# Fourier mixing of the sample tokens from a quarter of the spectrum, with mirrored copies

**Trace summary.** The page is one execution under the profiler, slowest core; times in us unless marked ns, Lnnn a source line. Parts: engine busy times, 40 slices in busy tenths (PEclk is TensorE's granted clock), DMA queues, the critical chain, the costliest instruction groups (busy, mean ns, idle before and its releaser), DMA issues.

```text
span 1444.1 us, 17878 instructions
## 1 busy us (share of the span) xinstructions
PE 1247.3 (86%) x6904; PEld 736.7 (51%) x6904; DVE 694.3 (48%) x1532; ACT 330.8 (23%) x669; POOL 259.1 (18%) x265
## 2 busy tenths in 40 slices
PE   3899998988998879999887989898899988898770
PEld 1456465445555434656443866544555544455440
DVE  3325375547345455464334277553744534344235
ACT  4411114410233111111113311442013411111112
POOL 4210110000101223333321007100000023323220
PEclk9899999999999999999999999999999999999995
DMA  9757530144406999999999550203550499999975
GB/s 349 276 183 252 192 102 12 59 135 160 177 30 241 378 352 415 392 409 382 374 415 358 199 204 22 91 30 95 211 233 30 175 378 418 417 417 418 417 310 224
DMA packets 74678, 358.56 MB, mean 248 GB/s; under 512 B 13325, under 2 KB 22411, under 8 KB 39400
## 3 DMA queue, kind: packets, MB, share of 16 engines
q1 hardware_dynamic: 59164, 324.39, 57.7%
q0 software_dynamic: 12704, 22.03, 4.2%
q10 hardware_dynamic: 2732, 11.08, 2.0%
HBM read 340.36 MB, written 31.23 MB: 257 GB/s over the span
## 4 chain that ended last, share of the span: by engine, by line
PE 60%; DMA 18%; DVE 13%; issue 3%; ACT 3%; SPq 2%; POOL 1%; ACTq 0%; POOLq 0%; DVEq 0%
PE ps L1325 9%; PE ps L1485 6%; PE ps L1500 6%; DMA hT<-in_exp_up 5%; PE ps L1247 5%; DMA work<-h_scratch,tabs 5%; PE ps L1208 3%; PE ps L1117 2%; PE ps L989 2%; PE ps L1179 2%; PE ps L1351 2%; PE ps L1154 2%; DMA ring<-in_exp_up 2%; PE ps L1042 1%; PE ps L1254 1%
## 5 line engine op out<-in xcount | busy, mean ns | idle before, releaser
L1485 PE MATMUL ps<-ring,work 128*64 128x256 f32 x1312 | 150.0, 381 | 7.9 <-DMA ring<-in_exp_up 7.9
L1325 PE MATMUL ps<-ring,yT 128*128 128x512 f32 x320 | 141.6, 595 | 0.0
L1485 PEld LDWEIGHTS ps<-ring,work 128*64 128x64 f32 x1312 | 96.6, 138 | 75.3 <-issue 31.5
L916 POOL DMA_INDIRECT y_scratch<-work,tabs x56 | 66.5, 1187 | 301.6 <-DVE work L2433 301.6
L911 POOL DMA_INDIRECT work<-h_scratch,tabs x60 | 62.2, 1037 | 273.4 <-DMA h_scratch<-work 248.6
L2114 DVE SCALAR_TENSOR_TENSOR work<-work,prmT 128x655 f32<-128x655 f32 x120 | 97.8, 894 | 0.0
L1325 PEld LDWEIGHTS ps<-ring,yT 128*128 128x128 f32 x320 | 59.2, 190 | 68.7 <-issue 68.6
L1247 PE MATMUL ps<-hT,ring 128*128 128x512 f32 x192 | 90.3, 614 | 1.1 <-DVE ring L2131 1.1
L1877 ACT ACTIVATE work<-ps 64x256 f32<-64x256 f32 x56 | 21.0, 375 | 283.3 <-PE ps L1485 283.2
L1485 PE MATMUL ps<-inv_s,work 128*64 128x256 f32 x304 | 68.9, 380 | 3.5 <-ACT work L1870 1.8
L1485 PE MATMUL ps<-mix_s,work 128*64 128x256 f32 x304 | 69.0, 380 | 0.0
(11 more groups left out here) (417 smaller groups left out, 2174.4 us busy)
## 6 DMA issues: line engine op xcount, KB each, us to landing
ring<-in_exp_gate SPq DMA_DIRECT2D x41, 1024.0 KB, 9.7
ring<-in_exp_up SPq DMA_DIRECT2D x41, 1024.0 KB, 13.0
ring<-in_ada_w SPq DMA_DIRECT2D x39, 1024.0 KB, 7.3
tables<-in_exp_down SPq DMA_DIRECT2D x25, 1024.0 KB, 13.1
ring<-in_exp_down SPq DMA_DIRECT2D x22, 1024.0 KB, 9.9
inv_s<-in_exp_gate SPq DMA_DIRECT2D x19, 1024.0 KB, 9.4
mix_s<-in_exp_up SPq DMA_DIRECT2D x19, 1024.0 KB, 12.3
ring<-in_w_in SPq DMA_DIRECT2D x16, 1024.0 KB, 9.3
```

The source lines that it names most:

```text
L916: pool.indirect_dma_start(Y_half, bass.IndirectOffsetOnAxis(ap=rows.bitcast(U32), axis=0), ye[:, s, :], None, bounds_check=2 * T * TOPK - ...
L1325: done = mm(ps[:, bank, :], yT[:, k, t * P:(t + 1) * P], wo[k // 2][:, k % 2, h * HALF:(h + 1) * HALF], start=(first and k == chunks[0]), ...
L1485: last = mm(ps[BR * q:BR * q + BR, 1, 0:FE], xe[:, s, kb, BR * h:BR * h + BR], w[q][:, k, :], start=(k == 0), stop=(k == KC - 1))
```

**Old kernel.**

- time, median of 3 runs: 1450.94 us (1447.18 to 1454.79)
- the profiled execution: 1446.13 us, its span 1444.1 us
- TensorE matmul busy: 86% of the span
- VectorE, ScalarE, GpSimd busy: 48%, 23%, 18%
- chain that ended last, by engine: PE 60%, DMA 18%, DVE 13%
- mean HBM traffic: 257 GB/s

**Reference program.**

```python
def fourier_mix(u):
    return jnp.fft.fft2(u.astype(jnp.float32), axes=(1, 2), norm='ortho').real.astype(u.dtype)
```

**Patch.** Frequencies 0 to 127 of cosine and sine are computed, with one further column for frequency 128: the cosine for even tokens and the sine for odd ones, since the other of each pair is zero. It takes the place of the sine's frequency 0, which is zero as well. The table has 256 columns in place of 512. Even and odd tokens' products share one bank and one eviction. GpSimd adds and subtracts 128 frequencies each (0 to 127 and 256 to 383), and sets to zero the two sine columns that are zero. ScalarE writes the other frequencies, after the eviction of k: per `c` and per cosine or sine one reversed copy of 2 x 127 columns, with the sign turned for the sine, and two copies of one column.

```diff
-    g = 2 * np.pi * (np.outer(split, half) % LS) / LS
-    c["mix_s"] = f(tile_rows(np.concatenate([np.cos(g), np.sin(g)], axis=1) / np.sqrt(LS * CH)))
+    g = 2 * np.pi * (np.outer(split, np.arange(P + 1)) % LS) / LS
+    middle = np.where(split[:, None] % 2 == 0, np.cos(g[:, P:]), np.sin(g[:, P:]))
+    c["mix_s"] = f(tile_rows(np.concatenate([np.cos(g[:, :P]), middle, np.sin(g[:, 1:P])], axis=1) / np.sqrt(LS * CH)))
...
-        feo = at(yflat, 0, 2, 2, 2, CH)
+        feo = at(yflat, 0, 2, 2, CH)
+        mix_h = at(mix_s[:, :, :].rearrange("p q t -> p (q t)"), 0, 4, CH)
...
GpSimd
                 pool.wait_ge(k_out, 32 * (l + 1))
+                pool.wait_ge(fo_ae, nth(l, fo_ae, 2))
+                even, odd = [feo[:, :, e, :].rearrange("p c (q f) -> p c q f", q=2) for e in range(2)]
                 for c in range(2):
-                    pool.wait_ge(fo_ae, nth(l, fo_ae, 2 * c + 2))
-                    pool.tensor_tensor(fA[:, c, :, 0:CH], feo[:, c, 0, :, :], feo[:, c, 1, :, :], ALU.add).then_inc(fo_ac, 1)
-                    pool.tensor_tensor(fA[:, c, :, CH:LS], feo[:, c, 0, :, :], feo[:, c, 1, :, :], ALU.subtract) \
-                        .then_inc(fo_ac, 1)
+                    pool.tensor_tensor(fA[:, c, :, 0:P], even[:, c, :, :], odd[:, c, :, :], ALU.add)
+                    last = pool.tensor_tensor(fA[:, c, :, CH:CH + P], even[:, c, :, :], odd[:, c, :, :], ALU.subtract)
+                last.then_inc(fo_ac, 1)
+                pool.wait_ge(fo_ac, nth(l, fo_ac, 1))
+                for c in range(2):
+                    last = pool.memset(fA[:, c, 1, 0:CH + 1:CH], 0.0)
+                last.then_inc(fo_ac, 1)
...
TensorE
                         for t in range(2):
-                            last = mm(ps[:, (6, 7, 0, 3)[2 * c + e], :], fX[:, 2 * e + t, c:CH:2], mix_s[:, 2 * e + t, :],
+                            last = mm(ps[:, 6 + c, e * CH:(e + 1) * CH], fX[:, 2 * e + t, c:CH:2], mix_h[:, 2 * e + t, :],
                                       start=(t == 0), stop=(t == 1))
-                        last.then_inc(fo_a, 1)
+                        if e:
+                            last.then_inc(fo_a, 1)
...
-                pe.wait_ge(fo_ac, nth(l, fo_ac, 4))
+                pe.wait_ge(fo_ac, nth(l, fo_ac, 3))
...
ScalarE
                 for c in range(2):
-                    for e in range(2):
-                        act.wait_ge(fo_a, nth(l, fo_a, 2 * c + e + 1))
-                        A(feo[:, c, e, :, :], ps[:, (6, 7, 0, 3)[2 * c + e], :].rearrange("p (q t) -> p q t", q=2), ACT.Copy) \
-                            .then_inc(fo_ae, 1)
+                    act.wait_ge(fo_a, nth(l, fo_a, 1 + c))
+                    A(feo[:, c, :, :], ps[:, 6 + c, :].rearrange("p (e f) -> p e f", e=2), ACT.Copy).then_inc(fo_ae, 1)
...
                 A(kraw[:, LS:T], ps[:, 2, P:2 * P], ACT.Copy).then_inc(at_ev, 1)
+
+                act.wait_ge(fo_ac, nth(l, fo_ac, 2))
+                for c in range(2):
+                    for q in range(2):
+                        sign = 1.0 - 2.0 * q
+                        waves = fA[:, c, q, 0:LS].rearrange("p (r f) -> p r f", r=2)
+                        A(waves[:, :, P + 1:CH], waves[:, ::-1, P - 1:0:-1], ACT.Copy, scale=sign)
+                        A(fA[:, c, q, P:P + 1], feo[:, c, q, P:P + 1], ACT.Copy)
+                        last = A(fA[:, c, q, CH + P:CH + P + 1], feo[:, c, q, P:P + 1], ACT.Copy, scale=sign)
+                last.then_inc(fo_ac, 1)
                 act.wait_ge(at_mm, nth(l, at_mm, 4))
                 A(vtok[:, 0:4, :], ps[:, 6, :].rearrange("p (t c) -> p t c", t=4), ACT.Copy).then_inc(at_ev, 1)
```

More of the change, by code:

```diff
@@ L485, in trunk @@
             (ln_mm, 1), (ln_ctr, 2), (ln_sq, 2), (ln_var, 1), (ln_rt, 2), (ln_out, 2), (ya_ok, 4),
-            (fo_x, 5), (fo_xe, 5), (fo_a, 6), (fo_ae, 6), (fo_ac, 4), (fo_be, 2), (fo_b, 2), (yc_ok, 2),
+            (fo_x, 5), (fo_xe, 5), (fo_a, 4), (fo_ae, 4), (fo_ac, 3), (fo_be, 2), (fo_b, 2), (yc_ok, 2),
             (at_mm, 5), (at_ev, 8), (at_rot, 64), (at_rope, 3), (kv_out, 32), (at_s, 20), (at_max, 5), (at_exp, 20),
@@ L668, in _ @@
                     in_unit(l, 1)
-                    for dst, name in ((mix_p, "mix_p"), (mix_c, "mix_c"), (mix_s, "mix_s")):
+                    for dst, name in ((mix_p, "mix_p"), (mix_c, "mix_c"), (mix_h, "mix_s")):
                         table(dst, name, tab_in)
@@ L674, in _ @@
                 if l > 0:
-                    table(mix_s, "mix_s", tab_in)
+                    table(mix_h, "mix_s", tab_in)
                     table(inv_s, "inv_s", tab_in)
@@ L695, in _ @@
                 out_unit(l, 0)
-                sp.wait_ge(fo_a, nth(l, fo_a, 4))
+                sp.wait_ge(fo_a, nth(l, fo_a, 2))
                 ada_piece(25 + 16 * l)
@@ L1201, in _ @@
                 wa = [wbuf(ATT_U + h, 4, 512) for h in range(2)]
-                pe.wait_ge(fo_ae, nth(l, fo_ae, 6))
+                pe.wait_ge(fo_ae, nth(l, fo_ae, 4))
                 for m, bank, col in ((0, 0, 0), (1, 1, 0), (2, 4, P)):
@@ L1733, in _ @@
                 for c in range(2):
-                    for e in range(2):
-                        act.wait_ge(fo_a, nth(l, fo_a, 2 * c + e + 1))
-                        A(feo[:, c, e, :, :], ps[:, (6, 7, 0, 3)[2 * c + e], :].rearrange("p (q t) -> p q t", q=2), ACT.Copy) \
-                            .then_inc(fo_ae, 1)
+                    act.wait_ge(fo_a, nth(l, fo_a, 1 + c))
+                    A(feo[:, c, :, :], ps[:, 6 + c, :].rearrange("p (e f) -> p e f", e=2), ACT.Copy).then_inc(fo_ae, 1)
                 for c in range(2):
-                    act.wait_ge(fo_a, nth(l, fo_a, 5 + c))
+                    act.wait_ge(fo_a, nth(l, fo_a, 3 + c))
                     A(fA[:, c, :, LS:T], ps[:, 1 + c, 0:CH].rearrange("p (q t) -> p q t", q=2), ACT.Copy) \
```

**After the run.** New time over old: 0.995, so faster.

| | kernel before | changed kernel |
|---|---|---|
| time on record, median of 4 runs each | 1451.81 us (1447.18 to 1454.79) | 1443.5 us (1442.96 to 1444.97) |
| ratio, with its 95% interval | | 0.995 (0.9926 to 0.9974) |
| the same kernels later: 29 and 12 runs | 1450.48 us (1445.59 to 1458.92) | 1448.14 us (1443.63 to 1454.37) |
| ratio, with its 95% interval | | 0.9987 (0.9967 to 1.0007) |
| profiled execution, its span | 1446.13 us, 1444.1 us | 1442.99 us, 1441.1 us |

The gain is small, and its size depends on how many runs one takes: 8.3 us in four runs each, 2.3 us in the later and larger set.

A forecast was written before the change was run, and what follows sets the result against it. The prediction took TensorE to bound the kernel where the change acts: 3.6 us gained in layer 1, less 0.3 for the mirrored copies, plus 1.3 in layer 0, make 4.6 us, so 1446.3 us, range 1439.5 to 1451.5.

The forecast's parts named there:

- Layer 1, 3.6 us less 0 to 0.5 lost: Layer 1's token transform on TensorE: 7.13 us of matmul passes become 3.5, gaining 3.6 us, with 0 to 0.5 us lost to mirrored copies.
- The copies fit behind the projections: Layer 1: GpSimd ends near 893.5, ScalarE's copies at 896.5, its next eviction moves from 900.34 to 896.7; 0 to 0.5 us lost.
- strongest way to the other side: Layer 1: GpSimd's work runs past the taps, copies delay the channel transform some 10 us, about 1459 us; slower by over 0.5%: 0.08.
- Layer 0, 1 to 1.8 us: Layer 0's token transforms, alternating with modulation pieces: TensorE waits for the last piece, so 1 to 1.8 of 3.6 us come through.
- The table is worth nothing: Loading of the token table: the change saves 0.5 MB where the prediction saw no wait on it, so no gain was counted.
- All of the lead reaches the end: After the Fourier group: what follows, even the transfer-bound experts, starts earlier by the whole 4.6 us.
- The size of the whole: Whole kernel: 4.6 us faster, 1446.3 us; chances 0.2 faster by over 0.5%, 0.72 within 0.5%, 0.08 slower by over 0.5%.

**Why the prediction was right, and where it missed.**

The change halves the columns of the token transform of a Fourier mixer and fills in the rest with mirrored copies. The forecast was 4.6 us faster, 1446.3 us.

**The main cause.** The time went down because TensorE, which bounds the kernel around the Fourier group in layer 1, has 3.4 us less to do there: the products took 3.71 us in place of 7.13, and the way from the first of them to the channel transform 42.62 us in place of 46.03. Doing every product twice in the changed kernel, with all else of the change left in, brought it back to 46.07 us and the kernel to 1451.57 us, over the 1450.48 us of the kernel before. Doing that in layer 1 alone gave 1451.58 us, in layer 0 alone 1448.99 us.

**Layer 1, 3.6 us less 0 to 0.5 lost.** Right: 3.4 us. The sixteen passes over 256 columns took 3.71 us, where 3.5 had been worked out from the projection's passes, and nothing was lost to the copies.

**The copies fit behind the projections.** Right, with more room than forecast. In layer 1 GpSimd's first add was forecast to be held until VectorE's convolution taps end, and it was: it took 27.16 us, and the like ones behind the taps 0.72. Forecast for what follows were 4 us of GpSimd and 3 us of ScalarE; it was 2.9 and 2.1 us, and ScalarE then stood idle for 2.50 us until TensorE had work for it. The forecast's strongest way to the other side, copies that hold up the channel transform, did not come. On this hold the Trainium skill (page "SBUF — State Buffer", section "Who interferes with whom") says that a VectorE instruction with two SBUF inputs contends with a GpSimd instruction that reads SBUF. The trace agrees: each tap multiplies one tensor in SBUF and adds another, the add reads SBUF, and it ended 0.6 us after the last tap.

**Layer 0, 1 to 1.8 us.** This is the term that was mis-sized: it is 0.1 us over all traces of this stretch that have the products once, and 0.6 us in the profiled pair. In layer 0 TensorE also works off the modulation's weights, which stream in as 1 MB pieces, between the token products. The forecast had seen that the last piece decides when TensorE goes on, but let its arrival move up with the two groups of products ahead of its issue. It hardly did: the piece landed 13.0 us after the first product in both traces of the changed kernel, and 13.4 and 13.3 us in the two with the old products, while the waits for pieces grew from 2.46 to 5.56 us. The step that failed is the release. The last piece's transfer was issued 6.06 us after the first product in the kernel before and 5.97 us after it in the changed one, since the earlier piece whose use releases it was on its way for 4.8 and 4.7 us from about the first product on. That transfer, and not the products, set the issue once the products were shorter. From issue to landing the last piece then took 7.3 and 7.0 us. With the products doubled in layer 0 alone the mean rose by 1.0 us (-1.4 to 3.0). That experiment isn't clean: the last piece took some 1.5 us longer from issue to landing than in the changed kernel, since half a MB of the pieces issued behind it was moved ahead of it, for a reason not found.

**The table is worth nothing.** Right as far as the time shows it: the changed kernel with its table padded to the old 1 MB took 1446.82 us, with the small one 1448.14, by the means 1.1 us less (from 3.3 less to 1.1 more).

**All of the lead reaches the end.** Not in the pair of traces, and on average it can't be told, for the intervals are wider than what could be lost. The profiled execution of the changed kernel was 5.85 us ahead at the channel transform of layer 1 and 3.0 at the end, since 44 matmuls after a wait for a transfer ran for 12.08 us in place of 9.04, at a granted clock of 0.76 where it had been 1.00. A second trace of the changed kernel had 11.99 us there, those with the padded table or one layer's products doubled 10.7, that with both layers' doubled 9.04, and one of the kernel before with half its table 10.7; nothing of the change is there, but whether its shorter products make the low clock likelier at this point stays open.

**The size of the whole.** By the traces it is 3.4 us and 0.1 to 0.6 us, 3.5 to 4.0 us; the mean of 28 runs with halved products (the changed kernel's 16, and 12 with the padded table) is 3.2 us (1.9 to 4.5) below that of 52 runs of the kernel before, and without the changed kernel's first four runs 2.6 us (1.3 to 4.0). The interval leaves room for a small part of the gain to be lost to the clock. The first measurement, four runs each, had shown 8.3 us. What it shows beyond some 4 us is most likely the spread of executions: the 12 later runs of the same kernel reach from 1443.63 to 1454.37 us, and the four first ones lay between 1442.96 and 1444.97. That isn't shown, as the four were run at another time and perhaps on another chip. So the 8.3 us are in part luck, as far as the record goes, and don't speak for the forecast's size: of its 4.6 us the 1.3 us for layer 0 hardly came. The two explanations that would have made the larger figure a property of the change, the table and a stronger effect of layer 0, were both tested, and neither bore it out.

**What to carry to other kernels.**

Work taken from the bounding engine pays in full only where nothing else arrives at the same point: 3.4 us in layer 1, 0.1 to 0.6 us in layer 0, where the same edit turned into waits for transfers. Before counting on such a gain, ask of every wait behind the removed work what issues the transfer it waits for, and whether that too will come earlier or is itself waiting for a transfer: here the issue moved by 0.09 us for 1.7 us of products taken away ahead of it. And where single executions of one kernel differ by 10 us, a difference of a few us is read from stretches of the trace that repeat to 0.05 us, and the time of few runs is only a check on it.

**What the runs showed of the hardware.**

- A GpSimd add of two SBUF tiles of 128x256 took 0.72 us on its own and 27.16 us when it came up while VectorE ran its taps back to back; it wasn't let in between two of them, though they started 0.81 us apart, about 33 times in that stretch, and ended 0.6 us after the last. In the kernel before, an add of twice the size took 27.72 us; both had 26.6 us to the end of the taps.
- ScalarE copies of one column took 0.19 us each and started 0.09 us apart; the reversed copy of 2 x 127 columns took 0.41 us. The four reversed and eight single ones together took 2.1 us. What reading backwards costs isn't shown, as no copy of that size was made forwards.
- After waits for transfers of 2 to 4 us TensorE ran at the lower of its two clocks, 1.2 GHz, in some executions at once, in some after a few matmuls, and in one not at all. After a wait of 3.72 us (products of layer 0 doubled) the granted clock was 0.50 from the first matmul on for 4.5 us. After waits of 2.03 us (kernel before) and 2.15 us (changed) at the same place it stayed at 1.00 in one and was 0.74 over the next 12 us in the other. In the changed kernel a pair of 512-column passes (L1216) took 1.71 us at first and 0.86 us later, and the same attention projections of layer 0 took 26.6 us in some traces and 28.6 to 29.1 in others. The Trainium skill (page "TensorE: Matmul & The Clock Gate", section "HAM oscillation — how this bites in real kernels") describes a fall of the clock in waits for transfers between bursts of matmuls; the traces agree with it here, in six of the seven that waited 1.97 to 2.15 us at that place; it cost 3.04 us in the case shown. It is a part of why runs of one kernel differ.
- 52 runs of the kernel before reach from 1445.59 to 1458.92 us, with a standard deviation of 2.8 us.
